# Expert gates scattered into DRAM by GpSimd, in place of one-hot products on TensorE

### What is the reference?

```python
def peer_ffn(xm, w_query, sub_keys, expert_u, expert_v):
    ...
        q = (xblk @ w_query).reshape(B, TOKEN_BLOCK, N_PEER_HEADS, 2, SUBKEY_DIM)
        s = jnp.einsum('bthpd,hpnd->bthpn', q, sub_keys).astype(jnp.float32)
        vals, idx = lax.top_k(s, PEER_TOPK)
        cand = vals[..., 0, :, None] + vals[..., 1, None, :]
        cand_idx = idx[..., 0, :, None] * N_KEYS + idx[..., 1, None, :]
        ...
        top_s, pos = lax.top_k(cand, PEER_TOPK)
        eidx = jnp.take_along_axis(cand_idx, pos, axis=-1)
        g = jax.nn.softmax(top_s, axis=-1).astype(xblk.dtype)
        u = expert_u[eidx]
        h = jnp.einsum('btd,bthkd->bthk', xblk, u)
        act = jax.nn.gelu(h, approximate=False) * g
        return jnp.einsum('bthk,bthkd->btd', act, expert_v[eidx])
```

### What was edited?

The gate matrix lies in DRAM (`gate_rows`, one per layer, 16.8 MB), as 128 rows of 128 by 256. GpSimd fills it with zeros in sixteen 1 MB stores, spread over the stages ahead of the up units. VectorE closes the picks of each token half with an index per pick. GpSimd then issues, for each head and pick, one indirect DMA that adds 128 gates (one per token of a half) at 128 places: 16 per head, 128 per half, 256 per layer. A head's scatters wait for those of the same half's head before, as two heads can pick the same expert. Each down unit loads its row of gates beside its row of `h`. The weights of the down units wait for all scatters of the layer. The stores of `h` move from GpSimd to ScalarE, with three slots in place of two. The one-hot products, the turns of the picks and all that served them go.

```diff
+ZERO_ROWS = 8
+SCATTER_ORDER = [(0, h) for h in range(4)] + [(n, h + 4 * (1 - n)) for h in range(4) for n in range(TT)] + \
+    [(1, h) for h in range(4, 8)]
...
+        def load_gates(l, j):
+
+            sp.dma_start(GV[:, j % 4, :], gate_rows[l].rearrange("(j i t) one -> j i (t one)", j=KEYS, i=P)[j, :, :])\
+                .then_inc(rows_fetched[j % 4], 16)
+
         def load_values(l):
...
-            sp.wait_ge(onehots_free, 2 + BATCHES * (l + 1))
             at, end = spans[st.name]
+            sp.wait_ge(c_stored, 32)
+            for tt in range(TT):
+                sp.wait_ge(gates_scattered[tt], 16 * SCATTERS * (l + 1))
             for j in range(KEYS):
                 if j >= 4:
                     sp.wait_ge(gate_done, KEYS * l + j - 3)
-                sp.wait_ge(h_stored[j % 2], 16 * (KEYS // 2 * l + j // 2 + 1))
+                sp.wait_ge(h_stored[j % H_SLOTS], stored_of_slot(j % H_SLOTS, l, j + 1))
                 load_h(l, j)
+                load_gates(l, j)
...
-            for u in range(KEYS):
-                pool.wait_ge(group_free, 2 + U.g + u + 1)
-                pool.dma_start(h_spill[u, :, :], h_view(u)).then_inc(h_stored[u % 2], 16)
-            pool.wait_ge(onehots_free, 2 + BATCHES * (l + 1))
...
+            zeroed = gate_rows[l].rearrange("(c i n w) one -> c i n (w one)", c=KEYS // ZERO_ROWS, i=P, w=P)
+            marks = [(f"w_in.{l}", k) for k in range(17, 32, 4)] + [(f"attn_o.{l}", k) for k in (1, 5)] + \
+                [(f"w_out.{l}", k) for k in (1, 5)] + [(f"query.{l}", k) for k in range(1, 32, 4)]
+            pool.wait_ge(constants_set, 3)
+            for c, (name, k) in enumerate(marks):
+                pool.wait_ge(halves_free, SLOTS + 2 * (stages[name].s + k))
+                pool.dma_start(zeroed[c, :, :, :], zeros[:, :].unsqueeze(1).broadcast_to([P, 2 * ZERO_ROWS, P]))\
+                    .then_inc(zeros_stored[l], 16)
+            pool.wait_ge(zeros_stored[l], 16 * len(marks))
+            for tt, h in SCATTER_ORDER:
+                if h == 0:
+                    pool.wait_ge(choices_ready, TT * l + tt + 1)
+                pool.wait_ge(gates_scattered[tt], 16 * (SCATTERS * l + TOPK * h))
+                for k in range(TOPK):
+                    at = h * TOPK + k
+                    pool.indirect_dma_start(
+                        gate_rows[l], bass.IndirectOffsetOnAxis(A(GATE_INDEX + P * tt + at, 1).bitcast(U32), 0),
+                        A(CHOICES + 384 * tt + 2 * P + at, 1), None, compute_op=ALU.add)\
+                        .then_inc(gates_scattered[tt], 16)
...
+            def store_h(u):
+
+                act.wait_ge(group_free, 2 + U.g + u + 1)
+                act.dma_start(h_spill[u, :, :], h_slots[:, u % H_SLOTS, :]).then_inc(h_stored[u % H_SLOTS], 16)
+
             for u in range(KEYS):
...
-                for b in batches_of(u):
-                    act.wait_ge(unweighted_ready, first + b + 1)
-                    act.wait_ge(onehots_free, first + b + 1)
-                    for n, part in weighed_by_scalar(b):
-                        t = BATCH * b + n
-                        last = act.activation(by_weight[b % 2][:, n, part, :], unweighted[:, n * P:(n + 1) * P], ACT.Copy,
-                                              scale=weight_parts[part][:, t:t + 1])
-                    last.then_inc(weighted_ready, 1)
...
+            def close_choices(tt):
+
+                dve.wait_ge(top_exp, seen("top_exp"))
...
+                step(dve.tensor_copy(A(GATE_INDEX + P * tt, P).bitcast(U32), index))
+                step(tt_op(w3, w3, small[:, 8:16].unsqueeze(2).broadcast_to([P, PEER_HEADS, TOPK]), MUL))
+                settle()
+                dve.sem_inc(choices_ready, 1)
...
             for tt in range(TT):
...
                     step(nc.vector.max(vals[:, n, 8:16], repl[:, n, :]))
                     feed_after(193)
                 settle()
+                if tt:
+                    close_choices(0)
...
-            for b in range(BATCHES):
-                while fed[0] <= GATES_FROM + b:
-                    feed()
...
-                tt_op(batch(unweighted), keys, over_tokens(1, b), ALU.is_equal).then_inc(unweighted_ready, 1)
-                dve.wait_ge(onehots_free, first + b + 1)
-                tt_op(batch(hot_i[:, b % 2, :]), keys, over_tokens(0, b), ALU.is_equal).then_inc(onehots_ready, 1)
...
+            close_choices(1)
             while fed[0] < KEYS:
                 feed()
...
-                tt_op(AP_[:, j % 2, :].unsqueeze(2), HV[:, j % 4, :].unsqueeze(2),
-                      gates[:, :, bass.ds(j, 1)], MUL).then_inc(gate_done, 1)
+                dve.wait_ge(rows_fetched[j % 4], 16 * (KEYS // 4 * l + j // 4 + 1))
+                tt_op(AP_[:, j % 2, :], HV[:, j % 4, :], GV[:, j % 4, :], MUL).then_inc(gate_done, 1)
...
-                for n in range(BATCH):
-                    out = banks[2 * (b % 2) + n // 2][:, (n % 2) * T:(n % 2 + 1) * T]
-                    last = pe.matmul(out.rearrange("p (n w) -> p n w", n=2), hot_i[:, b % 2, n * P:(n + 1) * P],
-                                     by_weight[b % 2][:, n, :, :], start=True, stop=True)
-                last.then_inc(onehots_free, 1)
```

More of the change, by code:

```diff
@@ L59 @@
 EARLY_FOLDS = 2
-BATCH = 4
-TURN_AT, GATES_FROM = 57, 60
 EXP_AT = (22, 50)
 SEARCH_PER_UNIT = 1600
+ZERO_ROWS = 8
+SCATTER_ORDER = [(0, h) for h in range(4)] + [(n, h + 4 * (1 - n)) for h in range(4) for n in range(TT)] + \
+    [(1, h) for h in range(4, 8)]
 POOL_MIX_AFTER = 28
@@ L207, in plan @@
     return out, order, place, spans, folded, fold_at, placed
-COLUMNS = [("final_norm", KT)]
+COLUMNS = [("final_norm", KT), ("tokens", TT)]
 for _l in range(DEPTH):
@@ L248, in column_places @@
     return out, at
-TABLES = [("ident", P), ("iota", P), ("cos1", T), ("sin1", T), ("inv_count", POOL_GROUPS * T),
+TABLES = [("ident", P), ("cos1", T), ("sin1", T), ("inv_count", POOL_GROUPS * T),
           ("cos2", T), ("sin2", T), ("cos2_q", T), ("sin2_q", T), ("swap2", P), ("mask", GRID_W)]
@@ L283, in __call__, with build @@
         return self.at[name]
-def build(nc, ctx, stream, columns, tables, x_in, ctx_in, rpb, c_rows, norm_rows, head_rows, h_spill, c_spill, gate_spill, out):
+def build(nc, ctx, stream, columns, tables, x_in, ctx_in, rpb, c_rows, norm_rows, head_rows, h_spill, c_spill, gate_spill, gate_rows, out):
     stages, order, place, spans, folded_units, fold_at, _ = plan()
@@ L313, in build @@
     AL = nc.alloc_sbuf_tensor_at("AL", [P, 2, T], F32R, offset=side_at + 4 * 8 * T)
[L314 to L317, removed]
+    HS = side[:, 10 * T:12 * T].rearrange("p (n w) -> p n w", w=T)
     c_rows_at = side[:, 0:2 * D]
@@ L328, in build @@
     ident = sb("ident", [P, P])
-    iota = sb("iota", [P, P])
+    zeros = sb("zeros", [P, P])
     mean_d = sb("mean_d", [P, P])
@@ L342, in build @@
     view_coef = sb("view_coef", [P, 2, KT])
-    routed = sb("routed", [P, 3, T])
-    c_kept_at = -(-nc.sbuf_base // 32) * 32
+    H_SLOTS = 3
+    h_slots = sb("h_slots", [P, H_SLOTS, T])
     c_kept = sb("c_kept", [P, 2, D // 2])
-    by_weight = [nc.alloc_sbuf_tensor_at(f"by_weight{n}", [P, BATCH, 2, P], F32R, offset=at)
-                 for n, at in enumerate((side_at + 4 * 2 * HOT, c_kept_at))]
     c_experts, c_context, unread_experts = (
@@ L369, in build @@
     banks = [bank[:, i, :] for i in range(8)]
[L370 to L375, removed]
     def A(at, n):
@@ L389, in column @@
         return cols[:, at + k:at + k + n]
-    gates = arena[:, :].rearrange("p (t j) -> p t j", j=KEYS)
     FIRST_COLUMNS_AT = [UNIT * n for n in range(8)] + [14336 + UNIT * n for n in range(4)] + \
@@ L416, in build @@
     DECODE, DECODED = 25088, 25088 + 5 * P
+    GATE_INDEX = 25088 + 10 * P
+    GATE_ROWS = 28672
+    GV = tiles(GATE_ROWS, 4)
     CTX, BIAS, X2, TAB2, RMS2 = 0, 2048, 10240, 14336, 16128
@@ L505, in build @@
     experts_c_loaded = sem("experts_c_loaded")
-    kept_c_loaded = sem("kept_c_loaded")
     context_c_loaded = sem("context_c_loaded")
@@ L550, in build @@
     choices_ready = sem("choices_ready")
[L551 to L558, removed]
+    zeros_stored = [sem(f"zeros_stored{l}") for l in range(DEPTH)]
+    gates_scattered = [sem(f"gates_scattered{n}") for n in range(TT)]
+    rows_fetched = [sem(f"rows_fetched{i}") for i in range(4)]
+    h_stored = [sem(f"h_stored{i}") for i in range(H_SLOTS)]
     h_loaded = [sem(f"h_loaded{i}") for i in range(4)]
@@ L563, in build @@
     row_ready = sem("row_ready")
-    onehots_free = sem("onehots_free")
-    gate_banks_free = sem("gate_banks_free")
     evacuated = sem("evacuated")
@@ L610, in build, with stored_of_slot @@
     SLOTS = 4
[L611 to L627, removed]
+    SCATTERS = PEER_HEADS * TOPK
+    def stored_of_slot(slot, l, u):
+        per_layer = len(range(slot, KEYS, H_SLOTS))
+        return 16 * (per_layer * l + len(range(slot, u, H_SLOTS)))
     block = ctx.enter_context(nc.Block())
@@ L634, in folds_by @@
```

(153 more changed lines are left out.)

### What did one profiled run look like?

How to read it: one execution, slowest core, us unless ns; L and a number is a source line. 1 busy time by engine, 2 the same in 40 slices (tenths; PEclk the granted TensorE clock), 3 DMA queues, 4 the chain that set the end, 5 groups by cost and what they waited for, 6 DMA issues and landing times.

```text
span 3421.7 us, 62996 instructions
## 1 busy us (share of the span) xinstructions
PE 3372.1 (99%) x21598; PEld 3026.2 (88%) x21598; DVE 2960.2 (87%) x6340; ACT 2088.8 (61%) x4401; POOL 208.6 (6%) x373
## 2 busy tenths in 40 slices
PE   9999999999999999999999999999999999999998
PEld 6989999988888988999998878999988788889887
DVE  7886989989998887989998988898887888889877
ACT  5554569975555664559985555545554755556655
POOL 0000111100000000111110000000001000000000
PEclk9999999999999999999999999999999999999999
DMA  8576666578886748676667777787766188786674
GB/s 324 200 241 233 226 219 193 192 258 293 277 295 211 260 167 270 223 229 196 192 225 272 261 274 246 244 273 229 249 229 210 57 277 271 238 269 221 207 238 152
DMA packets 250728, 798.99 MB, mean 234 GB/s; under 512 B 31472, under 2 KB 64240, under 8 KB 250368
## 3 DMA queue, kind: packets, MB, share of 16 engines
q1 hardware_dynamic: 230832, 738.82, 65.2%
q0 software_dynamic: 19664, 57.37, 5.0%
HBM read 759.87 MB, written 36.20 MB: 233 GB/s over the span
## 4 chain that ended last, share of the span: by engine, by line
PE 83%; DVE 10%; DMA 3%; ACT 2%; issue 1%; SPq 0%; DVEq 0%; POOL 0%; ACTq 0%
PE bank L2791 12%; PE bank L2793 11%; PE bank L2792 11%; PE bank L2813 9%; PE bank L2906 9%; PE bank L2907 8%; PE bank L2908 8%; PE bank L2814 4%; DVE wl L1507 3%; DMA raw<-stream 2%; PE bank L3199 2%; PE bank L2816 1%; ACT wh L897 1%; PE bank L3182 1%; DVE raw L1541 1%
## 5 line engine op out<-in xcount | busy, mean ns | idle before, releaser
L897 ACT ACTIVATE wh<-raw 128x512 fp32r<-128x512 f32 x1916 | 1164.6, 630 | 798.1 <-PE bank L2908 339.2
L1507 DVE TENSOR_TENSOR wl<-raw,wh 128x512 fp32r<-128x512 f32 x1900 | 1256.6, 688 | 318.7 <-ACT wh L897 310.8
L2791 PE MATMUL bank<-XHL,wh 128*128 128x256 f32 x3104 | 888.1, 286 | 9.0 <-DVE wl L1507 4.8
L2793 PE MATMUL bank<-XHL,wl 128*128 128x256 f32 x3104 | 878.1, 283 | 0.0
L2792 PE MATMUL bank<-XHL,wh 128*128 128x256 f32 x3104 | 877.7, 283 | 0.0
L2791 PEld LDWEIGHTS bank<-XHL,wh 128*128 128x128 f32 x3104 | 593.0, 191 | 21.9 <-DVE wl L1507 5.7
L2792 PEld LDWEIGHTS bank<-XHL,wh 128*128 128x128 f32 x3104 | 593.5, 191 | 0.9
L2793 PEld LDWEIGHTS bank<-XHL,wl 128*128 128x128 f32 x3104 | 593.5, 191 | 0.0
L2906 PE MATMUL bank<-wh,AH 128*128 128x512 f32 x1464 | 574.2, 392 | 3.5 <-DVE wl L1507 0.9
L2907 PE MATMUL bank<-wl,AH 128*128 128x512 f32 x1464 | 570.5, 390 | 0.0
L2908 PE MATMUL bank<-wh,AL 128*128 128x512 f32 x1464 | 570.3, 390 | 0.0
(11 more groups left out here) (353 smaller groups left out, 4841.0 us busy)
## 6 DMA issues: line engine op xcount, KB each, us to landing
raw<-stream SPq DMA_DIRECT2D x1316, 512.0 KB, 4.4
side<-h_spill SPq DMA_DIRECT2D x256, 128.0 KB, 4.6
h_spill<-side POOLq DMA_DIRECT2D x252, 128.0 KB, 3.6
arena<-stream SPq DMA_DIRECT2D x24, 512.0 KB, 15.2
arena<-norm_rows POOLq DMA_DIRECT2D x40, 128.0 KB, 4.9
arena<-rpb POOLq DMA_DIRECT2D x16, 256.0 KB, 4.9
arena<-gate_spill POOLq DMA_DIRECT2D x10, 256.0 KB, 4.6
X<-x_t SPq DMA_DIRECT2D x2, 512.0 KB, 5.6
```

Source lines behind the costliest of these rows:

```text
L897: act.activation(wh[:, n % 4, :], raw[:, q % 4, HALF * half:HALF * (half + 1)], ACT.Copy).then_inc(hi_ready, 1)
L1507: tt_op(wl[:, n % 4, :], raw[:, q % 4, HALF * half:HALF * (half + 1)], wh[:, n % 4, :].bitcast(F32), SUB).then_inc(lo_ready, 1)
L2791: pe.matmul(out, wh[:, n % 4, a:b], moving_h, start=start, stop=False, skip_group_check=check)
L2793: return pe.matmul(out, wl[:, n % 4, a:b], moving_h, start=False, stop=stop, skip_group_check=check)
```

### How long did it take before?

| what | before |
|---|---|
| time, median of 3 runs (lowest to highest) | 3424.9 us (3421.11 to 3426.99) |
| span of the profiled execution | 3421.7 us |
| TensorE matmul busy | 3372.1 us (99%) |
| VectorE busy | 2960.2 us (87%) |
| ScalarE busy | 2088.8 us (61%) |
| GpSimd busy | 208.6 us (6%) |
| moved by DMA | 798.99 MB, mean 234 GB/s |

### Faster or slower?

Slower: a run takes 14.1% more time than it did.

| | before | after |
|---|---|---|
| time, median | 3424.6 us | 3905.1 us (3898.4 to 3912.9, 4 runs) |
| ratio | 1 | 1.1407, 95% interval 1.1393 to 1.1420 |
| span of the profiled execution | 3421.7 us | 3896.6 us |

The account below looks back on a forecast made before the run. TensorE was taken as the limit where the change acts, until the down units wait for GpSimd's scatters. 3425 us before, plus 22 (11 lost per layer) and 8 (down units, zero fill), gave about 3455 us, range 3360 to 3640.

Parts of the forecast that it names:

- the direction and the place: Slower, chance 0.52; TensorE idle some 42 us a layer before the first down unit, which waits for the last scatter.
- the price of a scatter: On GpSimd beside the up units: 1.2 us per scatter, over twice a plain store's 542 ns.
- the zero fill: Zero stores of the gate matrix: allowed 8 us together with the added DMA load in the first layer's down units.
- The start of the chain: In the up units: the first 128 tokens' choices close about unit 33, near 411 us, and scatters can begin.
- The form of the sum: Over the whole kernel: each 0.1 us of a scatter's price is 51 us of the time.
- The hand-over from the last scatter to the first down unit: At the end of the up units: last scatter issued at 718 us, landed with first weights behind it near 727 us.
- What was earned: In the up units: gate products gone, 31 us a layer, some 63 us with the turns; units at 2.88 us.
- DMA in the down units: Gate rows add 128 KB per 2.75 us, some 48 GB/s, bringing the DMA share near 0.97 in the first layer.
- The way to the other side: Beside the up units: scatters at 1.0 us or less hide, time about 3365 us; chance of faster 0.42.

### Why was the prediction wrong?

The prediction was 3455 us, range 3360 to 3640, a loss of 30 us; 3905.1 us were measured. It had the direction and the place right and the size wrong: the price of a scatter, the term on which the whole sum hangs, was far too low.

**The main cause.** Each layer's gates are put in place in DRAM by 256 indirect adding DMAs (scatters), one after the other on GpSimd, and the down units' weights wait for the last. An instruction holds GpSimd for 1.54 us and is followed by 0.30 us of gap; with waits and some longer ones it is 2.01 us. The chain takes 514 us and has 268 us beside the up units, so TensorE stands idle for 255.7 us in the first layer and 255.9 us in the second, 512 us in all. Less the 61 us of gate products that are gone, and with some 29 us for the zero fill, that is the 480 us to within a few. With half of the scatters the kernel took 3420.6 us, and without the add, which shortens each one, 3613.4 us; this shows that it is the chain's length.

**The step that failed: the price of a scatter.** The prediction put it at 1.2 us from one to the next, as a bit over twice the 0.54 us of a plain store; 2.01 us were measured. It reasoned that 128 single words, each read before it is written, would make the price. The words don't: with 64 in place of 128 a scatter still held GpSimd for 1.40 us, and direct adding stores of 128 words to fixed places followed one another at 0.89 us. What costs is the instruction's form: 0.58 us for adding in place of writing, and 0.96 us from one to the next for taking the places from a list, each measured with the other kept. A plain store of the trace has neither, and so could not bound the price from above. The gap of 0.30 us behind each instruction and some 0.17 us of waits for the head before and of longer instructions had no term either. The Trainium skill, "DMA: Bandwidth & Descriptors", section "Anatomy of one DMA — SWDGE (gpsimd) path", calls the making of descriptors small, and says that many can be emitted before more of them show in the time; the trace agrees on the second point (64 further places cost 0.15 us). If the 1.54 us that GpSimd was held are that making, which no run here shows, it is not small for this form.

**The start of the chain** was put at 411 us; it was 432.5 us. The up units began 9 us later than before, beside the zero fill, and the first half's choices were closed 105 us behind the first Gelu, near unit 37 by the pace of 2.87 us (an estimate) and not near unit 33.

**The form of the sum held.** It said that each 0.1 us of a scatter is 51 us of the whole. With 2.01 us for 1.2 us that is 413 us. The first chain starts 21 us late and the second some 30 us (20 by the zero fill, 10 by the later choices); these take the place of the 8 us that were allowed for the fill and the down units: 3455 - 8 + 413 + 51 = 3911 us, where 3905 us were measured. The hand-over from the last scatter to the first down unit was put at 9 us and took 10 us.

**What was earned** was nearly as said: up units at 2.87 us, and 61 us in all for the gate products, where 63 us with the turns were forecast.

**DMA in the down units** was feared, near a share of 0.97. It was 0.95 and 0.92, and TensorE kept its pace (435 and 440 matmuls in 100 us; 437 and 436 before). The load of a row of gates cost nothing there that shows.

**The zero fill** got a part of 8 us; it cost some 29 us. Its sixteen stores a layer, 1 MB each, slow the stages ahead of the up units by 9 us in the first layer and 20 us in the second. In the query stage of the first layer the weights come late beside it: ScalarE waits 15.5 us for them, and the same matmuls take 101 us in place of 92 us, at a DMA share of 0.84 in place of 0.70. With direct adding stores to fixed places in place of the scatters the kernel took 3415.2 us; with one zero store a layer in place of sixteen besides it took 3372.7 us, and both stages were as long as before the change.

**The way to the other side** was given as 3365 us if scatters hide. With a quarter of the scatters, which do hide, the kernel took 3399.9 us: in it the stages beside the fill are 35 us longer than before (16 and 19 us), more than half of what the gate products give back. So the change as built would have gained some 25 us with scatters that hide, and not 60 us.

### What carries over to other kernels?

Before work moves to a queue that is idle, count its instructions and multiply by the price of that very form (indirect, adding), measured alone; a plain store's price says little. Then compare the chain with the time between the moment its first input is ready and the moment its last output is needed: here 514 us against 268 us. And a store that is "beside other work" takes its share of the stream that feeds that work: sixteen megabytes of zeros a layer cost 9 to 20 us each time.

The Trainium skill, "DMA: Bandwidth & Descriptors", section "SWDGE vs HWDGE vs iDMA", ties accumulating during a DMA to GpSimd's queue; so such a chain can't be shared out to other queues. No run here shows it.

### What did the runs show of the hardware?

- An indirect adding DMA of single words held GpSimd 1.54 us for 128 places and 1.40 us for 64; a writing one 0.96 us for 128. All were followed by 0.30 us of gap; direct adding stores, one every 0.887 us, were not.
- Words that are added are dear on the DMA engines: while nothing else ran the share was 0.24 at 0 GB/s, with 55 scatters in 100 us. That is 0.24 x 16 x 100 us over 55 x 128 words, some 55 ns of an engine per word, an estimate. It is the adding and not the single word: without the add the share was 0.02 with 31 scatters in 40 us, some 3 ns per word by the same sum:

```profile
740.00:780.00 40.00, 0.00 (x0) 0.00 (x0) 0.00 (x0) 0.00 (x0) 28.58 (x31) 0.50 0.02 0
```

- With the direct adding stores at their faster pace the DMA share beside the up units read above 1, and TensorE still did not wait, in the kernel with one zero store a layer:

```profile
560.00:600.00 40.00, 40.00 (x335) 40.00 (x335) 18.00 (x28) 19.59 (x42) 40.00 (x53) 1.00 1.10 232
```

- In the stall TensorE's granted clock was 0.50, the 1.2 GHz level, and the first matmuls of the down units ran at it: they began 0.42 us apart and 5 us later 0.23 us apart, as these rows of TensorE in order of time (after) show. Some twelve matmuls were slow, 2 to 3 us a layer.

```profile
957.15 0.63 PE L2817 MATMUL bank<-wl,AH 128*128 128x512 f32 x1
957.57 0.63 PE L2818 MATMUL bank<-wh,AL 128*128 128x512 f32 x1
...
961.93 0.40 PE L2817 MATMUL bank<-wl,AH 128*128 128x512 f32 x1
962.16 0.39 PE L2818 MATMUL bank<-wh,AL 128*128 128x512 f32 x1
962.39 0.39 PE L2816 MATMUL bank<-wh,AH 128*128 128x512 f32 x1
```
